# Two column blocks of a matrix tile: one after the other in place of in turn, in a two-layer hybrid inference step

## The chip, the cores and the metric

The kernel runs on one core of one Trainium2 chip. The metric is the device time of one execution in microseconds (us). A time is the median over several runs; one further execution was taken with the hardware profiler, and the rows below come from it. The clock that the chip grants to TensorE is shown as a share of its upper level, 2.4 GHz.

## The reference

One step of a network with two trunk layers over 128 context tokens and 256 latent tokens, all in float32, width 1024. Each layer is half a SwiGLU, a mixer, and half a SwiGLU again; each part has an RMSNorm with a shift, scale and gate that depend on a conditioning vector, and a residual add. Cut to what this change touches:

```python
def swiglu(h, w1, w2):                       # w1: 1024 x 5632, w2: 2816 x 1024
    a, b = jnp.split(h @ w1, 2, axis=-1)
    return (jax.nn.silu(a) * b) @ w2

def half_ffn(x, mod, j, g, w1, w2):
    return x + 0.5 * gate_of(mod, j) * swiglu(modulated_norm(x, g, mod, j), w1, w2)

# layer 0: u = h @ w_in (1024 x 2048), split into q, k, v, f:
#          neighbourhood attention on q, k, v, Fourier mixing on f, then @ w_out
# layer 1: u = h @ w_in (1024 x 5120), split into q, zf, zb, v, g:
#          a gated linear recurrence in both directions, then @ w_out
```

So there are four first matrices (w1), four second ones (w2), and two input and two output projections of the mixers.

## The kernel before, in words

All 384 tokens are worked on at once. Activations stand transposed: 128 channels on the partitions, tokens along the row, so a width of 1024 is KT = 8 channel tiles. Weights come from memory in chunks of 8 channel tiles x 256 columns, into one of two slots. ScalarE writes a chunk's high part (w_hi, line 660), VectorE the low rest (w_lo, line 1113). The normed input has a high and a low part too, xh and xl, with rows of 400 elements of which 384 are read. The gated values of an FFN (gg) and the mixer's result (yh, yl) have rows of 384.

A product of 128 channels by 128 columns by 384 tokens is done by `mm3` (line 1766) in three matmuls, high by high (line 1769), high weight by low input (1770), low weight by high input (1771). Each is 128x384, adds into one PSUM bank, and has a weight load of its own.

Such a chunk of 256 columns is two column blocks e = 0, 1 of 128, each of which has its own bank: banks 0 and 1 for slot 0, banks 2 and 3 for slot 1. One chunk is thus 2 x 8 products, 48 matmuls. In an FFN the two blocks are 128 columns of a and the same 128 of b. The functions that the change touches are these:

- `features` (line 1976): a chunk of a mixer's input projection whose result stands transposed: 4 of 8 chunks of the first mixer beyond its first two, 14 of the second one. Between products a callback `between(k)` puts in small tasks of the mixer (attention units, levels of the recurrence) or of the conditioning (`ada_rows`, `ada_back`).
- `w1_tile` (line 2034) in `ffn`: a chunk of a first matrix. In the loops it is called for slot 0 and slot 1 in turn; every second one has `turn`, which puts four transposes into the tile (`ada_turn`, line 1782, bank 7) for the conditioning of a later stage. With `entered` it is the third tile of a stage whose first two chunks work on the input before its norm; it then waits for each channel tile of xl.

Three other orders stand in the program and are not changed: `w2_tile` (line 2065) adds 22 products into one bank, `out_products` (line 2012) alternates the blocks at each channel tile, and `last_products` (line 2001) does a whole block and then the other.

TensorE takes its instructions in the order in which they are written. Before a tile it waits for the low weights (w_lo_done) and, in an FFN, until the gated values of the tile two before have been computed (g_ready). The last matmul of a tile raises `w_used`. ScalarE (silu of block 0, then the high part of the next weights) and VectorE (silu times block 1) follow on that semaphore, and the next load of the slot on the split.

Of the kernel before, what the change touches and what calls it, by code (L numbers as in the profile page):

```python
# [27 lines left out]
KT = D // P  # L28
# [113 lines left out]
def build(nc, x_prompt, x_sample, cache_k, cache_v, state_hgrn, c, c_ctx, ada_w, ada_b, norm_g,  # L142
# [5 lines left out]
    with ExitStack() as ctx:  # L148
# [3 lines left out]
        def sem(name):  # L152
            return ctx.enter_context(nc.semaphore(name))
# [112 lines left out]
        s_used = sem("w_used")  # L266
# [1498 lines left out]
        def _(pe):  # L1765
            def mm3(out, a, b, first, last):

                (ah, al), (bh, bl) = a, b
                nc.tensor.matmul(out, ah, bh, start=first, stop=False)  # L1769
                nc.tensor.matmul(out, ah, bl, start=False, stop=False)  # L1770
                return nc.tensor.matmul(out, al, bh, start=False, stop=last)  # L1771

            def hidden(k, a=0, b=T):
                return gg[:, k, 0, a:b], gg[:, k, 1, a:b]

            def normed(k, a=0, b=T):
                return xh[:, k, a:b], xl[:, k, a:b]

            def wtile(slot, k, width, a, b):
                return (w_hi[slot][:, k * width + a:k * width + b], w_lo[slot][:, k * width + a:k * width + b])  # L1780

            def ada_turn(p, s):

                pe.wait_ge(s_mac, 8 * (p - PAIRS_FIRST - rows_before[s]) + 8)
                pe.wait_ge(s_ada, p)
                for e in range(4):
                    last = nc.tensor.transpose(ps[7][:, e * P:(e + 1) * P],  # L1787
                                               acc[:, e // 2, e % 2 * P:(e % 2 + 1) * P], ident)
                last.then_inc(s_adaT, 1)
# [35 lines left out]
            for k in range(KT):  # L1825
                if k >= 4:
                    pe.wait_ge(s_x, k - 3)
                for tb in range(TB):
                    last = nc.tensor.transpose(ps[k % 4][:, tb * P:(tb + 1) * P], xin[:, tb, k * P:(k + 1) * P], ident)
# [72 lines left out]
            def raw_products(m, ws):  # L1902

                first = 8 * RAW_ENTRY[m]

                def of_norm(k):
                    late = STAGES[m - 1][0] != "ffn"
                    if k == (3 if late else 1):
                        mean_part(m, 0)
                    if k == (4 if late else 2):  # L1910
                        mean_part(m, KT - 1)
                    if k == (6 if late else 4):
                        spread(m)

                pe.wait_ge(s_ada, pair_at[m])
                for slot in range(2):
                    if STAGES[m - 1][0] != "ffn":
                        pe.wait_ge(s_x, 8 * m + 6 + 2 * slot)
                    pe.wait_ge(s_lo, BASE[m] + slot + 1)
                    for k in range(KT):  # L1920
                        if slot == 0:
                            pe.wait_ge(s_ml, first + k + 1)
                        for e in range(2):
                            last = mm3(ps[2 * slot + e][:, 0:TX], ws[slot][2 * k + e], (xh[:, k, 0:TX], xl[:, k, 0:TX]),
                                       k == 0, k == KT - 1)
                        if slot == 0:
                            of_norm(k)
                        elif k < KT - 1:
                            last.then_inc(s_xrd, 1)
                    last.then_inc(s_used, 1)  # L1930
# [45 lines left out]
            def features(m, n, slot, between=None):  # L1976

                pe.wait_ge(s_lo, n + 1)
                outs = [ps[2 * slot + e][:, 0:T] for e in range(2)]
                ws = [wtile(slot, k, 256, e * P, (e + 1) * P) for k in range(KT) for e in range(2)]  # L1980
                for k in range(KT):
                    for e in range(2):
                        last = mm3(outs[e], ws[2 * k + e], normed(k), k == 0, k == KT - 1)
                    if between and k < KT - 1:
                        between(k)
                last.then_inc(s_used, 1)

            def tokens(n, slot, between=None):
# [35 lines left out]
            def ffn(s):  # L2024
                n0, g0 = BASE[s], gh0[s]
                pa = pair_at[s]
                n_w1 = w1_pairs[s]
                late = int(s in RAW_ENTRY)

                def w1_weights(slot):  # L2030
                    return [[w[slot][:, (e * KT + k) * P:(e * KT + k + 1) * P] for w in (w_hi, w_lo)]
                            for k in range(KT) for e in range(2)]

                def w1_tile(cc, slot, turn=None, entered=None):

                    pe.wait_ge(s_gm, g0 + cc - 1)
                    pe.wait_ge(s_lo, n0 + cc + 1)
                    outs = [ps[2 * slot + e][:, 0:T] for e in range(2)]
                    ws = w1_weights(slot)
                    for k in range(KT):  # L2040
                        if turn and k == 2:
                            ada_turn(*turn)
                        if entered is not None:
                            pe.wait_ge(s_xl, 8 * entered + k + 1)
                        for e in range(2):
                            last = mm3(outs[e], ws[2 * k + e], normed(k), k == 0, k == KT - 1)
                    last.then_inc(s_used, 1)

                if late:
                    raw_products(s, [w1_weights(slot) for slot in range(2)])  # L2050
                    w1_tile(2, 0, None, s)
                    w1_tile(3, 1)
                else:
                    first_products(s, [w1_weights(slot) for slot in range(2)])
                with pe.Fori(1 + late, n_w1 + late) as i:
                    w1_tile(2 * i, 0)
                    w1_tile(2 * i + 1, 1, (pa + i - 1 - late, s))
                if n_w1 + late < FT // 2:
                    w1_tile(2 * (n_w1 + late), 0)
                    w1_tile(2 * (n_w1 + late) + 1, 1, (n_all - 1, s))  # L2060
                    with pe.Fori(n_w1 + late + 1, FT // 2) as i:
                        for slot in range(2):
                            w1_tile(2 * i + slot, slot)

                def w2_tile(d, bank, guard, turn=None, between=None):
                    if guard:
                        pe.wait_ge(s_x, 8 * (s + 1) + d - 1)
                    for half in range(2):
                        pe.wait_ge(s_lo, n0 + FT + 2 * d + half + 1)
                        pe.wait_ge(s_gl, g0 + HALF * (half + 1))  # L2070
                        for kk in range(HALF):
                            if turn and half == 0 and kk == 4:
                                ada_turn(*turn)
                            last = mm3(bank[:, 0:T], wtile(half, kk, P, 0, P), hidden(half * HALF + kk),
                                       half == 0 and kk == 0, half == 1 and kk == HALF - 1)
                            if between:
                                between(half, kk)
                        last.then_inc(s_used, 1)

                looped = n_pairs[s] > n_w1  # L2080
                w2_tile(0, ps[4], False)
                w2_tile(1, ps[5], False, (pa + n_w1 - 1, s) if looped else None)
                def finish(half, kk):

                    if half == 1 and 2 <= kk < KT + 1:
                        y_turn(kk - 2)
                    if half == 1 and kk == KT + 1:
                        mean_part(n_stages, 0)

                if s == n_stages - 1:  # L2090
                    with pe.Fori(1, KT // 2 - 1) as i:
                        w2_tile(2 * i, ps[4], True)
                        w2_tile(2 * i + 1, ps[5], True)
                    w2_tile(KT - 2, ps[4], True)
                    w2_tile(KT - 1, ps[5], True, None, finish)
                    return
                with pe.Fori(1, KT // 2) as i:
                    w2_tile(2 * i, ps[4], True)
                    w2_tile(2 * i + 1, ps[5], True, (pa + n_w1 + i - 1, s) if looped else None)
# [391 lines left out]
```

## Time and profile before

| what | value |
|---|---|
| median of 3 runs | 1647.02 us (1646.34 to 1652.39) |
| the profiled execution's own time | 1646.87 us |
| its span, first to last instruction | 1645.1 us |
| mean granted TensorE clock | 0.992 |
| TensorE busy | 1598.9 us, 97% of the span |
| VectorE busy | 1128.9 us, 69% |
| ScalarE busy | 662.5 us, 40% |
| matmuls | 11138 |

A matmul's start is recorded, its end is modelled; matmuls overlap in the pipeline, so the mean duration of one (about 336 ns) is longer than the distance from one start to the next. That distance is read from the timeline: the difference of two starts by the number of steps between them.

### The profile page before, as it was taken

How to read it: one execution, taken by the hardware profiler on the slowest of the kernel's cores; microseconds unless marked ns; L12 is line 12 of the kernel's file. 1: busy time of each engine (PE TensorE's matmuls, PEld its weight loads, DVE VectorE, ACT ScalarE, POOL GpSimd, SP SyncE). 2: the span in 40 equal slices, each digit the busy share in tenths (PEclk: the TensorE clock that was granted, in tenths of full speed). 3: DMA queues.
4: the chain of work that ended last, by engine and by line, in shares of the span. 5: the costliest groups of instructions: out<-in, count | busy, mean ns of one | idle time of the engine just before them, and what ended most of it. 6: DMA issues, size and time to landing. Idle time of an engine off the chain costs nothing.

```text
span 1645.1 us, 29265 instructions
## 1 busy us (share of the span) xinstructions
PE 1598.9 (97%) x11138; PEld 1547.5 (94%) x11138; DVE 1128.9 (69%) x1971; ACT 662.5 (40%) x958; POOL 147.9 (9%) x196
## 2 busy tenths in 40 slices
PE   5999999999999999999999999999999999999997
PEld 3999999988889999999999999989999899999997
DVE  4788886664557888877778876657777778853333
ACT  3443432344445333333533332356666545333223
POOL 0000220011010000000000000014122000000000
PEclk8999999999999999999999999999999999999999
DMA  9778655646344656556466656545332334644342
GB/s 307 192 194 241 176 163 168 185 156 204 103 150 126 193 175 187 160 169 182 129 191 182 188 160 172 180 161 187 106 102 85 110 103 139 180 117 126 107 131 83
DMA packets 349457, 261.88 MB, mean 159 GB/s; under 512 B 15305, under 2 KB 327106, under 8 KB 349378
## 3 DMA queue, kind: packets, MB, share of 16 engines
q1 hardware_dynamic: 326178, 191.03, 40.3%
q0 software_dynamic: 18432, 67.12, 12.6%
q10 hardware_dynamic: 4768, 2.62, 0.5%
q8 instruction: 57, 0.93, 0.2%
q14 instruction: 22, 0.18, 0.0%
HBM read 257.59 MB, written 3.15 MB: 158 GB/s over the span
## 4 chain that ended last, share of the span: by engine, by line
PE 88%; DVE 7%; DMA 2%; ACT 1%; issue 1%; SPq 0%; POOL 0%; DVEq 0%; ACTq 0%
PE bank L1769 26%; PE bank L1771 25%; PE bank L1770 25%; DVE w_lo L1113 2%; PE bank L1799 1%; PE bank L1787 1%; DMA ada<-in_ada_w 1%; DVE xf L1248 1%; PE bank L1953 1%; DVE xl L1258 1%; DMA first_ada<-in_ada_w 1%; PE bank L1863 1%; PE bank L2312 1%; DVE hk L1614 1%; PE bank L1968 1%
## 5 line engine op out<-in xcount | busy, mean ns | idle before, releaser
L1113 DVE TENSOR_TENSOR w_lo<-w_raw,w_hi 128x2048 fp32r<-128x2048 f32 (+1 forms) x188 | 394.1, 2096 | 292.3 <-ACT w_hi L660 291.4
L1769 PE MATMUL bank<-xh,w_hi 128*128 128x384 f32 (+1 forms) x1664 | 569.4, 342 | 5.2 <-DVE g_raw L1386 2.7
L1771 PE MATMUL bank<-xh,w_lo 128*128 128x384 f32 (+1 forms) x1664 | 559.1, 336 | 0.0
L1770 PE MATMUL bank<-xl,w_hi 128*128 128x384 f32 (+1 forms) x1664 | 558.8, 336 | 0.0
L660 ACT ACTIVATE w_hi<-w_raw 128x2048 fp32r<-128x2048 f32 (+1 forms) x188 | 325.4, 1731 | 255.8 <-PE bank L1771 255.5
L1769 PEld LDWEIGHTS bank<-xh,w_hi 128*128 128x128 f32 x1664 | 312.5, 188 | 11.7 <-issue 5.2
L1770 PEld LDWEIGHTS bank<-xl,w_hi 128*128 128x128 f32 x1664 | 312.7, 188 | 0.4
L1771 PEld LDWEIGHTS bank<-xh,w_lo 128*128 128x128 f32 x1664 | 312.4, 188 | 0.0
L1136 DVE SCALAR_TENSOR_TENSOR acc<-ada,cond,acc 128x256 f32<-128x256 f32 x616 | 271.0, 481 | 9.4
L1769 PE MATMUL bank<-gg,w_hi 128*128 128x384 f32 x768 | 260.5, 339 | 0.0
L1771 PE MATMUL bank<-gg,w_lo 128*128 128x384 f32 x768 | 257.7, 336 | 0.0
L1770 PE MATMUL bank<-gg,w_hi 128*128 128x384 f32 x768 | 257.6, 335 | 0.0
L588 POOL DMA_DIRECT2D ada<-in_ada_w x128 | 96.0, 751 | 1199.9 <-DVE acc L1136 914.2
L1769 PEld LDWEIGHTS bank<-gg,w_hi 128*128 128x128 f32 x768 | 144.2, 188 | 1.8 <-issue 1.8
L1770 PEld LDWEIGHTS bank<-gg,w_hi 128*128 128x128 f32 x768 | 144.3, 188 | 0.0
L1771 PEld LDWEIGHTS bank<-gg,w_lo 128*128 128x128 f32 x768 | 144.2, 188 | 0.0
L758 ACT ACTIVATE gg<-g_raw 128x384 f32 (+1 forms) x82 | 43.0, 525 | 240.2 <-DVE g_raw L1357 240.2
L755 ACT ACTIVATE silu_a<-bank 128x384 f32<-128x384 f32 x82 | 40.3, 491 | 205.5 <-PE bank L1771 201.4
L1368 DVE TENSOR_TENSOR gg<-g_raw,gg 128x384 f32 (+1 forms) x82 | 45.3, 553 | 13.4 <-ACT gg L758 13.4
L1337 DVE SCALAR_TENSOR_TENSOR x<-bank,hgate,x 128x128 f32<-128x128 f32 (+1 forms) x96 | 34.9, 410 | 14.5 <-PE bank L1771 14.4
L1357 DVE TENSOR_TENSOR g_raw<-silu_a,bank 128x384 f32<-128x384 f32 x82 | 44.8, 546 | 0.0
L1769 PE MATMUL bank<-w_hi,xh 128*128 128x256 f32 x144 | 42.1, 293 | 0.5 <-DVE w_lo L1113 0.5
(221 smaller groups left out, 1506.7 us busy)
## 6 DMA issues: line engine op xcount, KB each, us to landing
w_raw<-in_ffn_w SPq DMA_DIRECT2D x176, 512.0 KB, 5.0
ada<-in_ada_w POOLq DMA_DIRECT2D x128, 512.0 KB, 4.0
w_raw<-in_mix_w_in SPq DMA_DIRECT2D x56, 512.0 KB, 4.5
w_raw<-in_ffn_w SPq DMA_DIRECT2D x64, 384.0 KB, 3.7
w_raw<-in_ffn_w SPq DMA_DIRECT2D x64, 320.0 KB, 4.1
first_ada<-in_ada_w SPq DMA_DIRECT2D x8, 1024.0 KB, 13.4
w_raw<-in_mix_w_out SPq DMA_DIRECT2D x16, 512.0 KB, 4.5
bias<-in_na_rpb SPq DMA_DIRECT2D x16, 96.0 KB, 9.0
```

Of the source, the lines that this page charges most:

```text
L588: pool.dma_start(ada[half][:, :, :], src[:, half * 4:half * 4 + 4, bass.ds(col, 256)]).then_inc(s_adaw[half], 16)
L660: nc.scalar.activation(w_hi[slot][:, 0:size], w_raw[slot][:, 0:size], ACT.Copy).then_inc(s_hi, 1)
L755: nc.scalar.activation(silu_a[slot][:, :], ps[2 * slot][:, 0:T], ACT.Silu).then_inc(s_sa, 1)
L758: nc.scalar.activation(gg[:, bass.ds(cc, 1), 0, :].rearrange("p a t -> p (a t)"), g_raw[slot][:, :], ACT.Copy).then_inc(s_gh, 1)
L1113: nc.vector.tensor_tensor(w_lo[slot][:, 0:size], w_raw[slot][:, 0:size], w_hi[slot][:, 0:size].bitcast(F32), ALU.subtract).then_inc(s_lo, 1)
L1136: ins = nc.vector.scalar_tensor_tensor(acc[:, cnd, :], ada[half][:, k, :], scalar, acc[:, cnd, :], ALU.mult, ALU.add)
L1337: last = nc.vector.scalar_tensor_tensor(x[:, bass.ds(k, 1), a:b].rearrange("p a t -> p (a t)"), bank[:, a:b], hgate[:, bass.ds(k, 1), cnd] ...
L1357: nc.vector.tensor_tensor(g_raw[slot][:, :], silu_a[slot][:, :], ps[2 * slot + 1][:, 0:T], ALU.mult).then_inc(s_gm, 1)
L1368: nc.vector.tensor_tensor(gg[:, bass.ds(cc, 1), 1, :].rearrange("p a t -> p (a t)"), g_raw[slot][:, :], gg[:, bass.ds(cc, 1), 0, :].rearra ...
L1769: nc.tensor.matmul(out, ah, bh, start=first, stop=False)
L1770: nc.tensor.matmul(out, ah, bl, start=False, stop=False)
L1771: return nc.tensor.matmul(out, al, bh, start=False, stop=last)
```

## The change

The loops over e (column block) and k (channel tile) change places, in `features` and in `w1_tile` without `entered`. The inserted tasks are moved to the same number of products as before: `between(j)` after 2 (j + 1) products, `ada_turn` after 4. No other engine's instructions change.

```diff
                 outs = [ps[2 * slot + e][:, 0:T] for e in range(2)]
                 ws = [wtile(slot, k, 256, e * P, (e + 1) * P) for k in range(KT) for e in range(2)]
-                for k in range(KT):
-                    for e in range(2):
+                for e in range(2):
+                    for k in range(KT):
                         last = mm3(outs[e], ws[2 * k + e], normed(k), k == 0, k == KT - 1)
-                    if between and k < KT - 1:
-                        between(k)
+                        step = e * KT + k
+                        if between and step % 2 and step // 2 < KT - 1:
+                            between(step // 2)
                 last.then_inc(s_used, 1)
...
                     ws = w1_weights(slot)
-                    for k in range(KT):
-                        if turn and k == 2:
-                            ada_turn(*turn)
-                        if entered is not None:
+                    if entered is not None:
+                        for k in range(KT):
                             pe.wait_ge(s_xl, 8 * entered + k + 1)
-                        for e in range(2):
+                            for e in range(2):
+                                last = mm3(outs[e], ws[2 * k + e], normed(k), k == 0, k == KT - 1)
+                        last.then_inc(s_used, 1)
+                        return
+                    for e in range(2):
+                        for k in range(KT):
+                            if turn and e == 0 and k == 4:
+                                ada_turn(*turn)
                             last = mm3(outs[e], ws[2 * k + e], normed(k), k == 0, k == KT - 1)
                     last.then_inc(s_used, 1)
```

TensorE before, a tile of a first matrix in slot 1, the second product of channel tile 1 up to the first of channel tile 2 (L1787 are the four transposes of `ada_turn`, into bank 7):

```order
L1769 MATMUL bank3<-xh,w_hi1 128x384
L1770 MATMUL bank3<-xl,w_hi1 128x384
L1771 MATMUL bank3<-xh,w_lo1 128x384
L1784 ISA
L1785 REGISTER_ALU
L1787 MATMUL bank7<-cst,acc 128x128 x4
L1769 MATMUL bank2<-xh,w_hi1 128x384
L1770 MATMUL bank2<-xl,w_hi1 128x384
L1771 MATMUL bank2<-xh,w_lo1 128x384
```

The bank changes with every product. The same place with the change, channel tile 3 and 4 of the first column block:

```order
L1769 MATMUL bank2<-xh,w_hi1 128x384
L1770 MATMUL bank2<-xl,w_hi1 128x384
L1771 MATMUL bank2<-xh,w_lo1 128x384
L1784 ISA
L1785 REGISTER_ALU
L1787 MATMUL bank7<-cst,acc 128x128 x4
```

The transposes stand after 12 matmuls as before; the products around them now go to the same bank, and the change to bank 3 comes once, after 24 matmuls.

TensorE before, an input chunk of the second mixer in slot 1, the last product of channel tile 6 and what follows (L2312 is a level of the recurrence, 32x32 matmuls into banks 4 and 5):

```order
L1769 MATMUL bank3<-xh,w_hi1 128x384
L1770 MATMUL bank3<-xl,w_hi1 128x384
L1771 MATMUL bank3<-xh,w_lo1 128x384
L2312 MATMUL bank4<-hq0_76,ksum_82 32x32 x24
L2312 MATMUL bank5<-xf 32x32 x24
L1769 MATMUL bank2<-xh,w_hi1 128x384
L1770 MATMUL bank2<-xl,w_hi1 128x384
L1771 MATMUL bank2<-xh,w_lo1 128x384
```

With the change (the line 2312 has become 2318):

```order
L1769 MATMUL bank3<-xh,w_hi1 128x384
L1770 MATMUL bank3<-xl,w_hi1 128x384
L1771 MATMUL bank3<-xh,w_lo1 128x384
L2318 MATMUL bank4<-hq0_76,ksum_82 32x32 x24
L2318 MATMUL bank5<-xf 32x32 x24
```

The task stands after 42 matmuls of the tile in both; the six that follow go to banks 2 and 3 before, and all to bank 3 now.

## Rows read from the trace of the kernel before

**Rows 1.** Page: head, busy time of each engine.

```profile
span 1645.1 us, 29265 instructions
...
PE 1598.9 (97%) x11138; PEld 1547.5 (94%) x11138; DVE 1128.9 (69%) x1971; ACT 662.5 (40%) x958; POOL 147.9 (9%) x196
```

**Rows 2.** Page: the chain that ended last, by engine and by line.

```profile
PE 88%; DVE 7%; DMA 2%; ACT 1%; issue 1%; SPq 0%; POOL 0%; DVEq 0%; ACTq 0%
PE bank L1769 26%; PE bank L1771 25%; PE bank L1770 25%; DVE w_lo L1113 2%; PE bank L1799 1%; PE bank L1787 1%; DMA ada<-in_ada_w 1%; DVE xf L1248 1%; PE bank L1953 1%; DVE xl L1258 1%; DMA first_ada<-in_ada_w 1%; PE bank L1863 1%; PE bank L2312 1%; DVE hk L1614 1%; PE bank L1968 1%
```

**Rows 3.** Waits of TensorE, whole run: us in total, times, longest.

```profile
PE bank L1769 <- DVE g_raw L1386: 2.7, 2, 1.3
...
PE bank L1769 <- DVE w_lo L1113: 1.7, 2, 1.2
...
PE bank L1769 <- ACT hv L939: 1.0, 1, 1.0
```

**Rows 4.** TensorE's groups by shape: count | busy us, mean ns | idle before.

```profile
L1769 PE MATMUL bank<-xh,w_hi 128*128 128x384 f32 x1568 | 536.2, 342 | 5.2 <-DVE g_raw L1386 2.7 <-DVE w_lo L1113 1.2 <-ACT hv L939 1.0
```

**Rows 5.** Waits for TensorE, whole run.

```profile
ACT w_hi L660 <- PE bank L1771: 255.5, 69, 5.8
...
ACT silu_a L755 <- PE bank L1771: 201.4, 76, 4.3
```

**Rows 6.** Timeline of TensorE, first matrix of the first FFN: start us, us.

```profile
123.33 0.34 PE L1770 MATMUL bank<-xl,w_hi 128*128 128x384 f32 x1
...
139.69 0.34 PE L1771 MATMUL bank<-xh,w_lo 128*128 128x384 f32 x1
```

**Rows 7.** Timeline of TensorE, second matrix of the first FFN.

```profile
249.90 0.34 PE L1769 MATMUL bank<-gg,w_hi 128*128 128x384 f32 x1
...
255.97 0.33 PE L1771 MATMUL bank<-gg,w_lo 128*128 128x384 f32 x1
```

**Rows 8.** Timeline of TensorE, output projection of the second mixer.

```profile
1337.82 0.33 PE L1769 MATMUL bank<-yh,w_hi 128*128 128x384 f32 x1
...
1343.02 0.33 PE L1769 MATMUL bank<-yh,w_hi 128*128 128x384 f32 x1
...
1351.34 0.35 PE L1769 MATMUL bank<-xh,w_hi 128*128 128x386 f32 x1
```

**Rows 9.** Timeline of TensorE, input projection of the second mixer.

```profile
1098.82 0.34 PE L1770 MATMUL bank<-xl,w_hi 128*128 128x384 f32 x1
...
1106.84 0.34 PE L1771 MATMUL bank<-xh,w_lo 128*128 128x384 f32 x1
...
1119.93 0.34 PE L1770 MATMUL bank<-xl,w_hi 128*128 128x384 f32 x1
...
1121.69 0.34 PE L1771 MATMUL bank<-xh,w_lo 128*128 128x384 f32 x1
```

**Rows 10.** Stretches of first and second matrix: busy per engine, granted clock, DMA share.

```profile
core 0: us, PE busy (x) PEld busy (x) DVE busy (x) ACT busy (x) POOL busy (x), PEclk, DMA share, GB/s
60.00:225.00 165.00, 165.00 (x963) 164.68 (x963) 136.32 (x228) 66.53 (x68) 27.80 (x23) 1.00 0.72 199
240.00:320.00 80.00, 80.00 (x469) 79.87 (x468) 52.76 (x92) 22.37 (x22) 5.24 (x7) 1.00 0.60 176
```

## The prediction

> **What bounds the kernel now.** I read the page from the top first. TensorE is busy for 1598.9 us of a span of 1645.1 us, VectorE for 1128.9 and ScalarE for 662.5 [rows 1]. A matmul's end is modelled in this profile, so a busy share alone proves little; the chain of waits says it better: 88% of what ended last is TensorE work, and the three lines of the split product (1769, 1770, 1771) hold 26%, 25% and 25% of it, where VectorE has 7% and the DMAs 2% [rows 2]. The reader should see there that the time is decided by how densely these products follow each other. The third view is the list of TensorE's own waits. For the products that read the normed input it has few entries: 2.7 us for the gated values (g_raw), 1.7 us for low weight halves and 1.0 us for a copy of the second mixer (hv) [rows 3], and the group of 1568 such first products was idle for 5.2 us before them in the whole run [rows 4]. So nearly nothing that the changed tiles could wait for is left; their cost is their number times the distance from one start to the next. The other direction has large numbers: ScalarE waits 201.4 us for the end of first-matrix tiles before silu and 255.5 us before it splits the next weights [rows 5]. That is an engine off the critical path, idle because TensorE is the bound.
>
> **The distance between starts** is what I need next, and the timeline gives it. In the first FFN, after the four transposes of one column pair, I count 94 steps from 123.33 to 139.69 us: 16.36 / 94 = 174.0 ns [rows 6]. These are 36, 48 and 12 products of three neighbouring tiles without the first step, and the starts go on evenly across the tile ends. In the second matrix, whose 33 matmuls of one half all go to one bank, 35 steps from 249.90 to 255.97 us give 173.4 ns [rows 7]. In the output projection of the second mixer both orders stand side by side. Up to 1343.02 us the column blocks alternate at each channel tile: 30 steps from 1337.82 us, 5.20 / 30 = 173.3 ns. From 1343.02 us a whole block of 24 matmuls is done and then the other: 48 steps to 1351.34 us, 8.32 / 48 = 173.3 ns [rows 8]. In the input projection of the second mixer, where blocks alternate, an undisturbed tile takes 46 steps from 1098.82 to 1106.84 us, 174.3 ns; a short stretch between two inserted tasks, the dearest I found for these operands, takes 10 steps from 1119.93 to 1121.69 us, 176.0 ns [rows 9].
>
> **The change part by part.**
> *Number of instructions.* Nothing is added or removed. 77 first-matrix tiles (20 in the first FFN, 19 in each of three others) and 18 feature tiles (4 in the first mixer, 14 in the second) are put in another order; that is 95 x 48 = 4560 matmuls and as many weight loads. It agrees with the group: 1568 / 16 = 98 tiles, less the 3 tiles that enter a stage and keep their order [rows 4]. Term: 0.
>
> *Order of the products.* The distance after the change has no row of its own for these operands, so I bound it. The low end is 173.3 ns, what the output projection takes in just the new order [rows 8]: 3696 x (174.0 - 173.3) + 864 x (174.3 - 173.3) = 2.6 + 0.9 = 3.5 us less. The high end is 176.0 ns, the dearest stretch that these operands show [rows 9]: 3696 x 2.0 + 864 x 1.7 = 7.4 + 1.5 = 8.9 us more. I take no change, 174.0 and 174.3 ns, because the one place where both orders can be compared on the same operands has 173.3 ns in both [rows 8], so the order is worth less than 0.1 ns there; what sets the first matrices 0.7 ns apart from it must then lie in what they read (xh and xl have rows of 400 elements, where yh, yl and gg have 384), and that the change leaves alone. Term: 0, between -3.5 and +8.9 us.
>
> *Release of the banks.* The first column block is complete after 24 of 48 matmuls, but the semaphore that lets ScalarE and VectorE read the tile (w_used) still stands on the last matmul of the second block. Silu, the weight split and the load that follows start as before, so the waits of [rows 5] stay. The wait at a tile's start (for the g values of two tiles ago and the low weights) is in front of the same first matmul. Term: 0. If this cover went, the price is known: the 5.2 us that the group waited in all [rows 4].
>
> *What stands between the products.* The four transposes of the column pair come after 12 matmuls in both kernels, and a mixer task after every sixth matmul as before; they use other banks. What they wait for (products of VectorE, probabilities, keys) had the same time to come. The steps around them keep their place. Queues of SP and POOL hold the same rows in the same order. Term: 0.
>
> *Cover.* Should the tiles shrink by 3.5 us in all, VectorE, at 136.3 us of 165.0 in the first FFN, is the next engine, and still has 17% left there [rows 10]; nothing is late next.
>
> **Sum.** The profiled execution took 1646.87 us, 1645.1 of it span; the terms add 0. It stands 0.15 us under the median of the three runs, 1647.02. I predict **1646.9 us**.
>
> **A rule weighed against the trace.** In the first FFN's stretch TensorE's granted clock is 1.00, its 2.4 GHz level, while the products switch banks every three matmuls, and it is 1.00 in the second matrix, which does not switch [rows 10]. The Trainium skill, TensorE: Matmul & The Clock Gate, section "A second HAM failure mode: psum-queue depth-cycling", says that a kernel that cycled through banks in each iteration had many small idle times between groups of matmuls, so that the clock fell and rose again. By that rule the old order pays and the new one gains; the granted clock here does not agree with it. What it would give in this kernel is the first rival.
>
> **The rivals.**
> *Bank switches cost (faster).* If the 0.7 ns by which the first matrices lie over the second ones [rows 6, 7] are the price of changing the bank at each product, the new order loses nearly all of them: 14 of 15 switches go per tile. The time would be 1646.9 - 3.5 = 1643.4 us. For it: the tiles that alternate are the slower ones. Against it: the output projection alternates at 173.3 ns [rows 8].
>
> *A new channel tile for every product (slower).* Before, the moving operands xh and xl of one channel tile serve two products before the next tile comes, so 7 of 15 steps from product to product in a tile change it; now 14 of 15 do, and the last goes back to the first tile. In the mixer inputs the weights of neighbouring products also come to lie 256 columns apart where they lay 128 apart. If reading a new place costs, the place is each product's first matmul, 760 more of them in the 95 tiles, and the dearest stretch prices it: 176.0 ns, +8.9 us, 1655.8 us. It counts as slower by over 0.5% from 8.2 us on, that is 1.8 ns for each matmul or 10.8 ns for each added change of tile. For it: the normed inputs are read at an uneven distance, 174.0 to 176.0 ns [rows 6, 9], so something about their place does cost. Against it: the output projection, the second half of [rows 8], changes tile and jumps 256 columns at each product, at 173.3 ns.
>
> *Half a tile of lead (faster).* If the end of the first block's accumulation did free something early, at most the idle time of the group would go: 1646.9 - 5.2 = 1641.7 us [rows 4]. The code speaks against it: no semaphore moves.
>
> **How the numbers follow.** No change: 0.73. Bank switches: 0.18. New channel tile at its full price: 0.04. Lead: 0.02. For something else, either way, 0.03. A difference of 0.5%, 8.2 us, is about what a measurement of this kernel can tell from none. No rival on the fast side reaches it: faster by more is 0.02, from the unnamed cases alone. Slower by more is 0.04, the second rival and a remainder. Within 0.5% is 0.94. For the range the forecast and the bank rival are enough (0.91): the low end goes to 1643.0 us, below the bank rival; the high end to 1651.0 us, which takes in half of the second rival's price, as the runs shown themselves reach from 1646.34 to 1652.39.
>
> **What the profile would show.** If I am right: the groups of lines 1769 to 1771 on xh keep their counts and mean times; 94 steps of the same stretch take 16.3 to 16.4 us; ScalarE's wait for the tile's end stays near 201 us and TensorE's idle time before the group near 5 us. With the first rival the stretch falls to about 16.29 us (173.3 ns). With the second it grows to as much as 16.54 us (176.0 ns), and the excess sits on the first matmul after a change of channel tile. I would be wrong outright if a new wait stood before a tile, or if the granted clock dropped below 1.00 inside an FFN.

## The result and the profile after

The changed kernel takes 1659.2 us, the median of 6 runs (1656.86 to 1663.86), where the kernel before took 1648.56 in the runs beside it (6 runs, 1646.34 to 1652.39). The ratio is 1.0079, with a 95% interval of 1.0063 to 1.0094: slower by some 0.8%, outside the predicted range and on the side to which I gave 0.04. (The quotient of the two medians, 1.0065, is near the low end of that interval.)

The page of the changed kernel: head, busy time, and the chain by engine and by line.

```profile
span 1661.1 us, 29265 instructions
...
PE 1614.6 (97%) x11138; PEld 1563.8 (94%) x11138; DVE 1128.5 (68%) x1971; ACT 662.8 (40%) x958; POOL 148.3 (9%) x196
...
PE 89%; DVE 7%; DMA 1%; ACT 1%; issue 1%; SPq 0%; POOL 0%; DVEq 0%; ACTq 0%
PE bank L1769 26%; PE bank L1770 25%; PE bank L1771 25%; DVE w_lo L1113 2%; PE bank L1953 1%; PE bank L1799 1%; PE bank L1787 1%; DVE xf L1248 1%; DMA first_ada<-in_ada_w 1%; DMA ada<-in_ada_w 1%; DVE xl L1258 1%; PE bank L1940 1%; PE bank L2318 1%; PE bank L1863 1%; PE bank L1842 1%
```

The same number of matmuls keeps TensorE busy 15.7 us longer (1614.6 against 1598.9, [rows 1]); the other engines work as long as before, and the chain has the same shape [rows 2]. No new wait stands before the changed products. TensorE's groups, with count, busy us, mean ns and idle time before:

```profile
L1769 PE MATMUL bank<-xh,w_hi 128*128 128x384 f32 x1568 | 538.3, 343 | 5.1 <-DVE g_raw L1386 2.6 <-DVE w_lo L1113 1.1 <-ACT hv L939 1.0
L1770 PE MATMUL bank<-xl,w_hi 128*128 128x384 f32 x1568 | 531.7, 339 | 0.0
L1771 PE MATMUL bank<-xh,w_lo 128*128 128x384 f32 x1568 | 527.6, 336 | 0.0
L1769 PE MATMUL bank<-gg,w_hi 128*128 128x384 f32 x768 | 261.9, 341 | 0.0
```

The idle time before the first group is 5.1 us, 5.2 before [rows 4]. The engines that wait for TensorE wait a little longer, as they must when it is the bound and slower (201.4 and 255.5 us before, [rows 5]):

```profile
ACT w_hi L660 <- PE bank L1771: 259.6, 69, 5.8
...
ACT silu_a L755 <- PE bank L1771: 209.0, 77, 4.4
```

So the time must be in the distance between starts. The same 94 steps as in [rows 6], in the first matrix of the first FFN:

```profile
129.61 0.34 PE L1770 MATMUL bank<-xl,w_hi 128*128 128x384 f32 x1
...
146.12 0.34 PE L1771 MATMUL bank<-xh,w_lo 128*128 128x384 f32 x1
```

16.51 / 94 = 175.6 ns, where it was 174.0. The stretches between two sets of transposes lie at 175.7 and 176.1 ns in turn in the whole first matrix, and at 173.9 and 174.0 before, so the mean rise is about 1.9 ns. The surprise is the second matrix, whose code nobody touched. 264 steps in the last FFN, in the kernel before:

```profile
1540.76 0.34 PE L1769 MATMUL bank<-gg,w_hi 128*128 128x384 f32 x1
...
1586.52 0.34 PE L1769 MATMUL bank<-gg,w_hi 128*128 128x384 f32 x1
```

and the same matmuls in the changed one:

```profile
1555.14 0.34 PE L1769 MATMUL bank<-gg,w_hi 128*128 128x384 f32 x1
...
1601.78 0.34 PE L1769 MATMUL bank<-gg,w_hi 128*128 128x384 f32 x1
```

45.76 / 264 = 173.3 ns before, 46.64 / 264 = 176.7 ns now. In the first FFN's second matrix both distances occur, with the four transposes of a column pair (line 1787) between the stretches. Three stretches in order, first and last start each:

```profile
239.85 0.34 PE L1770 MATMUL bank<-gg,w_hi 128*128 128x384 f32 x1
...
253.28 0.34 PE L1771 MATMUL bank<-gg,w_lo 128*128 128x384 f32 x1
...
254.07 0.34 PE L1770 MATMUL bank<-gg,w_hi 128*128 128x384 f32 x1
...
276.60 0.34 PE L1771 MATMUL bank<-gg,w_lo 128*128 128x384 f32 x1
...
277.39 0.34 PE L1770 MATMUL bank<-gg,w_hi 128*128 128x384 f32 x1
...
300.35 0.34 PE L1771 MATMUL bank<-gg,w_lo 128*128 128x384 f32 x1
```

76 steps at 176.7 ns, 130 steps at 173.3, 130 steps at 176.6. In the kernel before, all five stretches of this matrix have 173.3. The granted clock is the upper level, 1.00, in these stretches of the changed kernel (columns as in [rows 10]):

```profile
60.00:225.00 165.00, 165.00 (x954) 164.68 (x953) 135.14 (x225) 65.78 (x67) 27.02 (x22) 1.00 0.73 196
240.00:320.00 80.00, 80.00 (x462) 79.89 (x461) 53.38 (x92) 20.15 (x16) 5.99 (x8) 1.00 0.56 164
1555.00:1601.00 46.00, 46.00 (x262) 46.00 (x261) 16.08 (x17) 11.97 (x10) 0.00 (x0) 1.00 0.38 112
```

From the starts of the first and last products of each stage the whole account can be made, in us:

| stretch | before | after | difference |
|---|---|---|---|
| four first matrices | 171.4, 191.8, 190.3, 189.6 | 173.2, 193.5, 192.1, 191.5 | +7.1 |
| four second matrices | 93.1, 93.1, 93.1, 94.4 | 94.4, 93.4, 94.4, 96.1 | 1.3 + 0.3 + 1.3 + 1.7 = +4.5 |
| two mixers with output projection | 178.4, 279.0 | 178.4, 277.8 | -1.2 |
| sum, from the first loop product to the last on `gg` | 1574.3 | 1584.7 | +10.5 |

(The differences are taken before rounding.) That is about the 10.6 us between the medians; the interval of the ratio, worth 10.4 to 15.5 us, has it at its low end. The two spans shown differ by 16.0 us; the other 5.6 lie ahead of the first loop product (60.9 us into the span before, 66.5 after). In the first 72 us the granted clock is 0.93 in the trace of before and 0.83 in that of the changed kernel. That is not the change: one of the experiments below (the last pair in turn) has the same code up to there and starts at 61.0.

### The profile page after: what moved, and what is told of

Read it like the earlier page. It is cut to its first block, busy times and chain, and to the rows that moved or that the text cites. A ratio compares the mean times of both kernels' runs of the same rounds, so it can differ in the third digit from the quotient of the medians.

```text
span 1661.1 us, 29265 instructions
## 1 busy us (share of the span) xinstructions
PE 1614.6 (97%) x11138; PEld 1563.8 (94%) x11138; DVE 1128.5 (68%) x1971; ACT 662.8 (40%) x958; POOL 148.3 (9%) x196
## 4 chain that ended last, share of the span: by engine, by line
PE 89%; DVE 7%; DMA 1%; ACT 1%; issue 1%; SPq 0%; POOL 0%; DVEq 0%; ACTq 0%
PE bank L1769 26%; PE bank L1770 25%; PE bank L1771 25%; DVE w_lo L1113 2%; PE bank L1953 1%; PE bank L1799 1%; PE bank L1787 1%; DVE xf L1248 1%; DMA first_ada<-in_ada_w 1%; DMA ada<-in_ada_w 1%; DVE xl L1258 1%; PE bank L1940 1%; PE bank L2318 1%; PE bank L1863 1%; PE bank L1842 1%
```

## The experiments

The edits are shown in short, against the changed kernel where nothing else is said. Three theories stood at the start. A: a product costs more when its moving operand starts at another place modulo 256 bytes than the product before; rows of xh and xl are 400 elements, 1600 bytes, 64 more than six times 256, so in the new order every product moves on by 64, and in the old one every second. B: staying in one bank costs. C: weight tiles that follow each other in memory cost.

**Same bank, other order of the channel tiles.** Tiles k and k + 4 are 6400 bytes apart, 25 times 256.

```diff
-                for e in range(2):
-                    for k in range(KT):
+                for e in range(2):
+                    for k in (0, 4, 1, 5, 2, 6, 3, 7):
```

> The changed kernel, but within each column block the channel tiles come in the order 0, 4, 1, 5, 2, 6, 3, 7 in place of 0 to 7. Rows of xh and xl are 1600 bytes, so tiles k and k + 4 start at the same place modulo 256 bytes: half the products now start as the one before them did, as in the kernel before. Theory A (a product whose operand starts at another place modulo 256 than the last one costs): first matrices back at about 174 ns a matmul from 176, time within 3 us of the kernel before (ratio 0.998 to 1.002). Theory B (staying in one bank from product to product costs): still 176 ns, ratio 1.006 to 1.009. Theory C (weight tiles that follow each other in memory cost): 174 ns, ratio 0.998 to 1.002.

Measured: 1646.86 us, ratio 0.9996 (0.9982 to 1.0011). The 94 steps:

```profile
125.99 0.34 PE L1771 MATMUL bank<-xl,w_hi 128*128 128x384 f32 x1
...
142.35 0.34 PE L1772 MATMUL bank<-xh,w_lo 128*128 128x384 f32 x1
```

16.36 / 94 = 174.0 ns, the kernel before to the last digit, and the last second matrix is back at 173.3. The whole loss is gone though the bank changes only once per tile: B falls. This run doesn't part A from C.

**Banks in turn, every product at another place.**

```diff
-                    for e in range(2):
-                        for k in range(KT):
+                    for k in range(KT):
+                        for e in range(2):
+                            # block 1 uses channel tile (k + 2) % 8
```

> The banks alternate at every product as in the kernel before, but the second block runs two channel tiles ahead of the first (0, 2, 1, 3, 2, 4, ...), so every product starts at another place modulo 256 bytes than the last, and no two weight tiles in sequence are neighbours. Theory A: 175.5 to 177 ns in the first matrices, ratio 1.004 to 1.01. Theory B: 174 ns, ratio 0.998 to 1.002. Theory C: 174 ns, ratio 0.998 to 1.002.

Measured: 1652.02 us, ratio 1.0018 (1.0005 to 1.0032).

```profile
124.91 0.34 PE L1771 MATMUL bank<-xl,w_hi 128*128 128x384 f32 x1
...
141.32 0.34 PE L1772 MATMUL bank<-xh,w_lo 128*128 128x384 f32 x1
```

16.41 / 94 = 174.6 ns: between the theories. The old alternation with other places is slower than the kernel before, which B and C don't give; but theory A asked for 175.5 or more. That every change of place costs alike cannot be right.

**Rows of 384 elements**, new order and old order.

```diff
-XP = T + 16
+xh, xl: rows of T = 384; the two shift columns of each row moved behind the last row
-    mm3(bank[:, 0:T + 2], w, (xh[:, k, 0:T + 2], xl[:, k, 0:T + 2]))
+    mm3(bank[:, 0:T], w, (xh[:, k, 0:T], xl[:, k, 0:T]))
```

> The changed kernel with rows of xh and xl of 384 elements (1536 bytes, six times 256), so that all channel tiles start at one place modulo 256 bytes; the product of the shift in the first two chunks of three stages (two columns of 386) is left out, worth under 1 us. Theory A: about 173.3 ns in the first matrices, as the second matrix took in the kernel before, ratio 0.996 to 1.000. Theory B and theory C: 176 ns as in the changed kernel, ratio 1.006 to 1.009. A fourth theory (D: the stream of matmuls settles into one of two paces after each interruption, whatever the places): stretches at 173.3 and stretches at 176.7 ns side by side, ratio between 0.998 and 1.012.

> The kernel before with rows of 384 elements, the product of the shift left out as above. Theory A: 173.3 ns in the first matrices from 174.0, ratio 0.996 to 0.999. Theories B and C: 173.3 to 174 ns, ratio 0.996 to 1.000. Theory D: both paces side by side.

Measured: new order 1645.55 us, ratio 0.9990 (0.9977 to 1.0003); old order 1646.71 us, ratio 1.0001 (0.9986 to 1.0016). The new order's steps:

```profile
123.37 0.34 PE L1774 MATMUL bank<-xl,w_hi 128*128 128x384 f32 x1
...
139.67 0.34 PE L1775 MATMUL bank<-xh,w_lo 128*128 128x384 f32 x1
```

16.30 / 94 = 173.4 ns; the old order has 16.30 us for the same steps (124.55 to 140.85). With one place for all rows the order of the products makes no difference. The old order's ratio, 1.0001, misses theory A's 0.996 to 0.999: its first matrices take 2.1 us less than before, but its second matrices 1.9 us more, which theory A had not reckoned with. This is where the new order's bank, channel tile and weight sequence are all kept and only the rows differ from the changed kernel: C falls with B, and so does my second rival as I had put it, a price for every new channel tile. What was said of theory D is there too: the second matrices have stretches at 176.7 beside 173.3, though the rows of `gg` have no step; the first matrices have not (all at 173.3 to 173.6).

**How the size of the step counts.** Two more orders and one more row length, all with whole column blocks as in the changed kernel:

```diff
-                    for k in range(KT):
+                    for k in (7, 6, 5, 4, 3, 2, 1, 0):       # first kernel
+                    for k in (0, 2, 4, 6, 1, 3, 5, 7):       # second kernel
...
-XP = T + 16
+XP = T + 8                                              # third kernel, order 0 to 7
```

> The changed kernel with the channel tiles of each column block from 7 down to 0: every product starts 64 bytes (modulo 256) below the one before it, in place of 64 above. Theory A (any change of the start's place modulo 256 costs alike): 175.9 ns in the first matrices, ratio 1.005 to 1.008. Theory A2 (the direction and size of the step decide; steps of +128 and -64 in turn took 174.6 ns): 173.3 to 174.7 ns, ratio 0.998 to 1.003.

> The changed kernel with the channel tiles of each column block in the order 0, 2, 4, 6, 1, 3, 5, 7: steps of +128 bytes modulo 256 but for one +192 and one +64 in a block of eight. Theory A: 175.9 ns in the first matrices, ratio 1.005 to 1.008. Theory A2: 173.3 to 175 ns, ratio 0.998 to 1.004.

> The changed kernel with rows of xh and xl of 392 elements (1568 bytes) in place of 400; nothing is left out. Every product starts 32 bytes (modulo 256) above the one before it in place of 64. Theory A: 175.9 ns in the first matrices, ratio 1.004 to 1.008. Theory A2: between 173.3 and 175 ns, ratio 0.998 to 1.004. If the length of the rows had nothing to do with it after all: 175.9 ns.

Measured ratios: 1.0024 (1.0006 to 1.0043), 1.0020 (1.0004 to 1.0035), 1.0057 (1.0034 to 1.0080). The 94 steps of the third:

```profile
129.65 0.34 PE L1770 MATMUL bank<-xl,w_hi 128*128 128x384 f32 x1
...
146.12 0.34 PE L1771 MATMUL bank<-xh,w_lo 128*128 128x384 f32 x1
```

| step of the start modulo 256 bytes, product to product | distance in the first matrices' stretches of 96, ns | ratio to before |
|---|---|---|
| 0 (rows of 384, new order) | 173.4 to 173.6 | 0.9990 |
| 0 and +64 in turn (before) | 173.9 to 174.0 | 1 |
| 0 and +64 in turn (0, 4, 1, 5 ...) | 173.9 to 174.0 | 0.9996 |
| -64 | 174.4 to 174.5 | 1.0024 |
| +128 and -64 in turn | 174.6 to 174.7 | 1.0018 |
| mostly +128 | 174.9 to 175.0 | 1.0020 |
| +32 | 175.2 to 175.3 | 1.0057 |
| +64 (changed kernel) | 175.7 to 176.1 | 1.0079 |

Theory A in its first form (any change costs alike) falls, and its second form fits the distances: sign and size of the step decide, and +64 is the dearest of those tried. My numbers for +32 under that form were 175 ns and a ratio of 1.004 at most, and both are exceeded. The ratio holds more than the first matrices: at +32 the second matrices take 5.8 us more than before, at -64 2.4 us, at mostly +128 1.2 us. A change by 128 bytes is not free and one by 25 x 256 is, so 256 fits as the period and 128 doesn't.

The traces show the period too. In the last FFN's first matrix of the changed kernel (516 matmuls from 1464.18 us on without an interruption) the distances run 171, 175, 177, 176, 179, 176, 175, 178, 168, 179, 183, 176 ns and come again, within 1 ns, after 12 matmuls. Those are 4 products, 4 x 64 = 256 bytes, and only half a column block. With rows of 392 they come again after 8 products of 32 bytes; with rows of 384 every product is like the one before it.

**Where the second matrix gets its pace.**

```diff
-                    with pe.Fori(n_w1 + late + 1, FT // 2) as i:
+                    # in the last FFN: one pair of tiles fewer in the loop,
+                    with pe.Fori(n_w1 + late + 1, FT // 2 - 1) as i:
                         for slot in range(2):
                             w1_tile(2 * i + slot, slot)
+                    # and that pair behind it with the blocks in turn
```

> The changed kernel, but the last two tiles of the last FFN's first matrix alternate between the blocks as before, 96 matmuls of 4560. The second matrix behind them, whose code nobody changed, took 176.7 ns a matmul over the whole last FFN in the changed kernel and 173.4 before. If it takes over the pace in which the first matrix leaves the stream (theory E): 173.4 ns in the last FFN's second matrix, some 1.8 us less in that stage, the three others as in the changed kernel, ratio 1.004 to 1.008. If its pace comes from elsewhere: 176.7 ns as before, ratio 1.005 to 1.009.

Measured: 1656.34 us, ratio 1.0048 (1.0026 to 1.0070). The last second matrix:

```profile
1549.74 0.34 PE L1769 MATMUL bank<-gg,w_hi 128*128 128x384 f32 x1
...
1595.50 0.34 PE L1769 MATMUL bank<-gg,w_hi 128*128 128x384 f32 x1
```

45.76 / 264 = 173.3 ns, from 176.7. The first matrix's other tiles kept their new pace. Two tiles in another order in front of it set the pace of the 504 matmuls behind that run without an interruption: what runs just ahead decides which of the two distances the second matrix has. That much of theory E holds. That it takes over the distance itself does not: in the last FFN, with the channel tiles from 7 to 0, the first matrix runs at 174.4 ns and the second behind it at 176.7, and with 0, 2, 4, 6 ... they run at 175.0 and 173.3; a clearer case follows below.

**One part of the change alone.**

```diff
 first kernel: w1_tile as changed, features as before
 second kernel: features as changed, w1_tile as before
```

> The kernel before with the new order in the first matrices alone (77 tiles), the mixer inputs in turn as before. If the loss comes from the first matrices (3696 matmuls x 1.9 ns = 7.0 us) and from the pace that the second matrices take over (4.5 us): all of it is here, ratio 1.005 to 1.008. If the mixer inputs carry half: 1.003 to 1.005.

> The kernel before with the new order in the mixer inputs alone (18 tiles, 864 matmuls). By the distances read in the changed kernel (175.3 to 175.4 ns from 174.7 to 174.8) it costs 0.6 us of TensorE, and the second mixer's stage, which was 1.3 us shorter in the changed kernel, may give that back: ratio 0.999 to 1.001, first and second matrices at 174.0 and 173.3 ns. If it carries half of the loss: 1.003 to 1.005.

Measured: the first matrices alone 1658.92 us, ratio 1.0066 (1.0046 to 1.0086); the mixer inputs alone 1647.68 us, ratio 1.0008 (0.9994 to 1.0022). The loss is the first matrices' and what follows them. My guess that the shorter second mixer belongs to the new order of its inputs was wrong: that stage takes 279.4 us with the mixer inputs alone and 277.7 with the first matrices alone. What makes it shorter was not pursued.

**Another place for all rows.**

```diff
+rows of 384 as above, xh and xl begin 16 elements (64 bytes) later
```

> The changed kernel with rows of 384 elements, the product of the shift left out, and all rows moved on by 64 bytes. Every product still starts at one and the same place modulo 256 bytes, but at another one than the weight tiles do. If only the step from one product's place to the next counts: 173.5 ns in the first matrices as without the move, ratio 0.997 to 1.001. If the place itself counts, relative to the weights: another distance, up to 176.7 ns, ratio up to 1.01.

Measured: 1645.18 us, ratio 0.9981 (0.9966 to 0.9995).

```profile
123.50 0.33 PE L1774 MATMUL bank<-xl,w_hi 128*128 128x384 f32 x1
...
139.79 0.34 PE L1775 MATMUL bank<-xh,w_lo 128*128 128x384 f32 x1
```

16.29 / 94 = 173.3 ns, and so in nearly all stretches. Another place for all rows changes the distance by 0.1 to 0.3 ns; the step between places was worth over 2. But the last second matrix, right behind a first matrix at 173.3 ns, now runs slow:

```profile
1536.50 0.34 PE L1773 MATMUL bank<-gg,w_hi 128*128 128x384 f32 x1
...
1583.14 0.34 PE L1773 MATMUL bank<-gg,w_hi 128*128 128x384 f32 x1
```

46.64 / 264 = 176.7 ns, where rows of 384 without the move have 173.3. So the second matrix does not inherit the distance of the stream before it, and a fast stream can leave a slow one behind it.

**The change with rows that all start at one place.**

```diff
-XP = T + 16
+XP = T + 64
+# the conditioning vectors, two small scale tables and the gate move into the unused row ends of xh,
+# the rows of vectors read at the start into the later place of silu_a
```

> The changed kernel with rows of xh and xl of 448 elements (1792 bytes, seven times 256) and nothing left out; room for them comes from small tensors that move into the unused ends of the rows. All channel tiles start at one place modulo 256 bytes again. If the step from product to product is the cause: 173.3 to 173.5 ns in the first matrices and mixer inputs near 174 ns, so 1.8 to 2.6 us less there than in the kernel before, less what the second matrices take back (0 to 4.6 us): ratio 0.997 to 1.001, and 0.990 to 0.994 of the changed kernel. If only the missing shift product had helped the runs with short rows: 175.9 ns and a ratio of 1.005 to 1.009.

Measured: 1644.19 us (12 runs), ratio 0.9973 (0.9958 to 0.9988).

```profile
125.22 0.34 PE L1772 MATMUL bank<-xl,w_hi 128*128 128x384 f32 x1
...
141.54 0.34 PE L1773 MATMUL bank<-xh,w_lo 128*128 128x384 f32 x1
...
1538.35 0.33 PE L1771 MATMUL bank<-gg,w_hi 128*128 128x384 f32 x1
...
1584.10 0.34 PE L1771 MATMUL bank<-gg,w_hi 128*128 128x384 f32 x1
```

16.32 / 94 = 173.6 ns in the first matrix, 45.75 / 264 = 173.3 in the last second matrix. With the new order kept and only the row length changed, the loss of 0.8% has become a gain of 0.3% over the kernel before. Of its 4.4 us from the first loop product to the last on `gg` (1569.8 against 1574.3), 1.6 lie in the first matrices and 2.9 in the two mixers, and the second matrices take the same time. Only the first share is explained here by the distance between starts; the two mixers took 454.5 us, and 454.2 in the kernel with the channel tiles from 7 to 0 and rows of 400, so their share need not come from the rows. That the change gains against before is thus not shown to be the work of the rows; that the loss is gone is.

## Why the prediction was wrong

*What bounds the kernel* was right: TensorE bounds it, the idle time before the products stayed at 5 us, and the loss is distance between starts times number of matmuls. (The 36, 48 and 12 "products" of the 94 steps are matmuls; the division is right.)

*Number of instructions, release of the banks, what stands between the products, cover*: these terms were 0, and nothing in the trace speaks against them: the products' idle time is 5.1 us against 5.2, and ScalarE's longer waits are a consequence.

*Order of the products* is the step that failed. I bounded it between -3.5 and +8.9 us and took 0, because the output projection of the second mixer has 173.3 ns in both orders [rows 8]. That comparison was on yh and yl, whose rows are 384 elements long, so every product there starts at the same place modulo 256 bytes in either order. I named the difference in the same sentence (rows of 400 and of 384) and concluded that the change leaves it alone. It does leave the rows alone, but the order decides how often the step between rows is taken: 7 of 15 times in a tile before, 15 of 15 now. Rows of 384 under xh and xl give 173.3 to 173.6 ns in both orders, and rows of 400 give 174.0 and 175.7 to 176.1. The term measures +7.1 us in the first matrices, near the upper bound of 7.4 for these tiles; the mixer inputs alone changed the whole by 0.08%, not clear of none.

*The second matrices* had no term, since their code did not change; that is the second step that failed. They hold another 4.5 us. Their stream, on operands whose places don't change modulo 256 bytes, has two steady distances here, 173.3 and 176.7 ns, and what runs ahead of it decides which. In the second matrices of before only the first occurs, so nothing there could have shown it. By what rule it is decided stays open: it is not the distance of the stream ahead.

*The rivals.* Bank switches were worth nothing: rows of 384 with 15 switches in a tile and with one, 1646.71 and 1645.55 us, the intervals of both ratios across 1. The Trainium skill's rule on cycling through banks (TensorE: Matmul & The Clock Gate, "A second HAM failure mode: psum-queue depth-cycling") finds no support in this kernel: the granted clock was 1.00 in the first matrices of both orders. My second rival, a new channel tile for every product, had the right direction, place and nearly the price of the first matrices, 176.0 ns, and I gave it 0.04 on the strength of the wrong control. Its mechanism was half right: not the new tile costs, but the step of its start. Its sign, an excess on the first matmul after a change of tile, did not come either: in the first matrices' stretches the mean distance is 174.3 ns up to a product's first matmul, 175.2 to its second and 178.4 to its third. The lead of half a tile didn't come, as no semaphore moved.

*The range* took in the bank rival and half of the second one. A bound of +8.9 us that nothing but one row on other operands spoke against should have been in it, with more than 0.04.

## What to carry to other kernels

Where TensorE's stream is dense, look at how far apart its consecutive moving operands start, not only at how many matmuls there are: rows whose length is a multiple of 256 bytes made the order of the products free here, and 64 bytes more made it cost about 2 ns of 174 for each matmul. A control from the same trace is one only if the operands lie in memory in the same way, so check the row lengths before borrowing a distance. And when a dense stream gets slower, measure the stages behind it too.

## What the runs showed of the hardware

The distance between dense 128x384 matmuls depends on the step of the moving operand's start modulo 256 bytes: 173.3 to 173.6 ns for no step, 175.7 to 176.1 for +64, 174.4 to 174.5 for -64. The Trainium skill (SBUF — State Buffer, "Door 1: The DMA port swizzle") gives 16 bytes as the line of that memory and says that an access that crosses to a new line pays. All steps from start to start here are multiples of 16 bytes and rows are read without a gap, so by that rule alone the row length would change nothing; the runs show that it does.

On the second matrices' operands, which have no step, the stream has two steady distances, 173.3 and 176.7 ns, at the same granted clock of 1.00. It keeps one of them over 504 matmuls, and the four transposes may change it or not. What picks the distance at such an interruption or at the start of a second matrix, and why +64 is dearer than -64, was not tried and stays open.
